# Column sections of an input projection, regrouped in the weight stream

**Profile.** One profiled execution on the slowest core, in us unless ns is written; L12 is line 12 of the kernel. 1 busy time (PEld: TensorE's weight loads), 2 busy tenths in 40 slices (PEclk: granted clock), 3 DMA queues, 4 the chain that ended last, 5 costly groups with the idle time before them and its releaser, 6 DMA issues.

```text
span 510.4 us, 5167 instructions; the slowest of 8 cores (508.3 to 510.4 us)
## 1 busy us (share of the span) xinstructions
PE 348.8 (68%) x2350; PEld 132.8 (26%) x2350; DVE 37.6 (7%) x82; ACT 34.6 (7%) x68; POOL 31.0 (6%) x79
## 2 busy tenths in 40 slices
PE   0787999968588878555794566666666666666654
PEld 0753445823265656100160110000000000001000
DVE  0230000333020001000020000000010000010000
ACT  3310003134000001000000000000000000000000
POOL 0785000100000000000000000000000000000000
PEclk9995999969789999756597555555555555556555
DMA  8999999999999999999999999999999999999991
GB/s 218 316 320 311 319 321 303 329 317 323 319 322 324 324 325 334 334 319 341 334 337 329 324 329 338 332 333 338 337 341 329 339 330 339 334 340 338 341 327 65
DMA packets 33480, 163.01 MB, mean 319 GB/s; under 512 B 2841, under 2 KB 3998, under 8 KB 21678
## 3 DMA queue, kind: packets, MB, share of 16 engines
q1 hardware_dynamic: 32976, 162.41, 96.7%
q10 hardware_dynamic: 482, 0.27, 0.3%
HBM read 162.41 MB, written 0.26 MB: 319 GB/s over the span
## 4 chain that ended last, share of the span: by engine, by line
issue 41%; DMA 39%; PE 12%; SPq 5%; ACT 1%; POOL 0%; DVE 0%; POOLq 0%
DMA ring<-w_in_dram 39%; PE bank L370 6%; SPq L298 5%; PE bank L322 4%; PE bank L518 1%; PE bank L359 1%; ACT row_all L613 0%; PE bank L416 0%; POOL stat L868 0%; ACT junk L620 0%; SPq L292 0%; DVE y_out L852 0%; PE bank L514 0%; POOLq L162 0%; POOL stat L933 0%
## 5 line engine op out<-in xcount | busy, mean ns | idle before, releaser
L322 PE MATMUL bank<-ring,h_own 128*32 128x256 f32 (+2 forms) x896 | 118.7, 649 | 63.4 <-DMA ring<-w_in_dram 63.3
L322 PEld LDWEIGHTS bank<-ring,h_own 128*32 128x32 f32 x896 | 24.1, 123 | 154.3 <-DMA ring<-w_in_dram 140.1
L322 PE MATMUL bank<-ring,h_all 128*32 128x256 f32 (+1 forms) x256 | 43.8, 813 | 27.1 <-DMA ring<-w_out_dram 15.9
L370 PE MATMUL bank<-ring,h_all 128*128 128x512 f32 x64 | 31.3, 646 | 2.0 <-DMA ring<-w_in_dram 2.0
L518 PE MATMUL bank<-h_all,ring 128*128 128x256 f32 x128 | 29.8, 386 | 0.0
L518 PEld LDWEIGHTS bank<-h_all,ring 128*128 128x128 f32 x128 | 23.7, 190 | 4.5 <-issue 1.6
L322 PEld LDWEIGHTS bank<-ring,h_all 128*32 128x32 f32 x256 | 8.4, 150 | 62.1 <-DMA ring<-w_out_dram 37.0
L322 PE MATMUL bank<-ring,ycT 128*32 128x512 f32 x64 | 15.5, 1061 | 9.4 <-DMA ring<-w_branch_dram 9.4
L322 PE MATMUL bank<-ring,yaT 128*32 128x512 f32 x64 | 15.5, 1060 | 8.7 <-DMA ring<-w_branch_dram 8.7
L342 PE MATMUL bank<-rstd_diag,x_tok 128*128 128x128 f32 x64 | 10.0, 334 | 16.1 <-DVE rstd_diag L693 16.1
L370 PEld LDWEIGHTS bank<-ring,h_all 128*128 128x128 f32 x64 | 12.9, 207 | 20.2 <-issue 20.2
(11 more groups left out here) (173 smaller groups left out, 189.2 us busy)
## 6 DMA issues: line engine op xcount, KB each, us to landing
ring<-w_in_dram SPq DMA_DIRECT2D x104, 1024.0 KB, 25.8
ring<-w_branch_dram SPq DMA_DIRECT2D x24, 1024.0 KB, 32.9
ring<-w_out_dram SPq DMA_DIRECT2D x16, 1024.0 KB, 32.0
ring<-mla_w_uq_dram SPq DMA_DIRECT2D x4, 768.0 KB, 17.3
x_tok<-x_dram SPq DMA_DIRECT2D x2, 1024.0 KB, 9.8
ring<-mla_w_ukT_dram SPq DMA_DIRECT2D x2, 1024.0 KB, 22.5
ring<-mla_w_uv_dram SPq DMA_DIRECT2D x2, 1024.0 KB, 24.9
ring<-pool_w_dram SPq DMA_DIRECT2D x1, 1024.0 KB, 22.9
```

Source lines behind the costliest of these rows:

```text
L322: last = mm(dst[group(j), 0:width], stationary(kt, j), w[:, t, j * width:(j + 1) * width], start=kt == 0 and not opened, stop=kt == n * kt ...
L370: last = mm(bank[tb], hT[:, kt, tb * P:(tb + 1) * P], w[:, t, :], start=kt == 0, stop=kt == KT - 1)
```

**Old kernel.**

- time, median of 3 runs: 509.56 us (508.18 to 511.25)
- profiled execution, span of the slowest core: 510.4 us (cores from 508.3 to 510.4)
- TensorE busy: 348.8 us, 68%
- VectorE, ScalarE, GpSimd busy: 37.6, 34.6, 31.0 us
- DMA: 163.01 MB, mean 319 GB/s over the span
- slots from w_in: 104 DMAs, 25.8 us from issue to landing (median)
- waits of the slot DMAs for TensorE to free a slot (L322): 93 times, 211.7 us

**Reference program.**

```
h = rmsnorm(x); proj = h @ w_in                     # (256, 2048) @ (2048, 13392)
c_q, c_kv, k_rope, z_a, u_b, z_b, q_c, k_c, v_c, gate_lr, z_c, gates = split(proj)
#   512  512   64   1024 1024 1024 512  512  1024   16     1024  3*2048  columns, in this order
y_a = mla(c_q, c_kv, k_rope) * silu(z_a)            # latent attention, 8 heads, chunk mask
y_b = pool(u_b) * silu(z_b)                         # windowed means, then a map of each group
y_c = gla(q_c, k_c, v_c, gate_lr) * silu(z_c)       # gated linear attention
p = [y_a @ w_branch[0], y_b @ w_branch[1], y_c @ w_branch[2]]
out = rmsnorm(x + sum(sigmoid(gates) * p) @ w_out)
```

**Modification.** Sections that are neighbours in `w_in` are streamed together: cq with ckv (two k-tiles in a slot), za with ub, zb with q and k, and v with zc (one k-tile in a slot each; v and zc have the 16 columns of gate_lr between them, which are streamed and not used). cqkv now comes first, then small; zc moves behind branch 1. The latent attention's steps stand between slots of zaub. Some PSUM banks are other ones, and the evictions follow the new order. The core of the diff:

```diff
-SLOT = 2048
+SLOT = 2 * WIDTH + G_RANK
 RING = 11
-SLOTS = {"za": (8, 2, WIDTH), "zb": (8, 2, WIDTH), "zc": (8, 2, WIDTH), "ub": (8, 2, WIDTH), "vc": (8, 2, WIDTH), "qk": (8, 2, 2 * LORA),
-         "ckv": (4, 4, LORA), "cq": (4, 4, LORA), "small": (1, KT, SMALL), "uq": (4, 1, HEADS * QW), "uk": (2, HEADS // 2, LORA),
-         "uv": (2, 2, WIDTH), "pool": (1, 2 * GROUPS, 256), "out": (16, 1, D)}
+SLOTS = {"cqkv": (8, 2, 2 * LORA), "small": (1, KT, SMALL), "zaub": (16, 1, 2 * WIDTH), "uq": (4, 1, HEADS * QW), "uk": (2, HEADS // 2, LORA),
+         "uv": (2, 2, WIDTH), "zbqk": (16, 1, WIDTH + 2 * LORA), "pool": (1, 2 * GROUPS, 256), "vczc": (16, 1, 2 * WIDTH + G_RANK),
+         "out": (16, 1, D)}
 for _n in range(3):
     SLOTS[f"gate{_n}"], SLOTS[f"branch{_n}"] = (16, 1, D), (8, 1, D)
 
@@ -73,16 +73,14 @@
     return [(name, k) for k in range(SLOTS[name][0])]
 
 
-def _mixed(name, other):
-
-    per = SLOTS[other][0] // SLOTS[name][0]
-    return [s for k, slot in enumerate(_all(name)) for s in (slot, *_all(other)[k * per:(k + 1) * per])]
-
-
-
-STREAM = (_all("za") + _mixed("ckv", "zb") + _all("small") + _all("cq") + _all("uq") + _all("uk") + _all("ub") + _all("uv")
-          + _all("pool") + _mixed("qk", "zc")
-          + [s for name in ("gate1", "branch1", "vc", "gate0", "branch0", "gate2", "branch2", "out") for s in _all(name)])
+def _some(name, first, end):
+    return [(name, k) for k in range(first, end)]
+
+
+
+STREAM = (_all("cqkv") + _all("small") + _some("zaub", 0, 5) + _all("uq") + _some("zaub", 5, 8) + _all("uk") + _some("zaub", 8, 16)
+          + _all("uv") + _some("zbqk", 0, 2) + _all("pool") + _some("zbqk", 2, 16)
+          + [s for name in ("gate1", "branch1", "vczc", "gate0", "branch0", "gate2", "branch2", "out") for s in _all(name)])
...
     source = {
-        "za": w_in_d[:, :, C_ZA:C_ZA + WIDTH], "zb": w_in_d[:, :, C_ZB:C_ZB + WIDTH], "zc": w_in_d[:, :, C_ZC:C_ZC + WIDTH],
-        "ub": w_in_d[:, :, C_UB:C_UB + WIDTH], "vc": w_in_d[:, :, C_VC:C_VC + WIDTH], "qk": w_in_d[:, :, C_QC:C_QC + WIDTH],
-        "ckv": w_in_d[:, :, C_KV:C_KV + LORA], "cq": w_in_d[:, :, C_Q:C_Q + LORA], "small": small_w,
+        "cqkv": w_in_d[:, :, C_Q:C_Q + 2 * LORA], "zaub": w_in_d[:, :, C_ZA:C_ZA + 2 * WIDTH],
+        "zbqk": w_in_d[:, :, C_ZB:C_ZB + WIDTH + 2 * LORA], "vczc": w_in_d[:, :, C_VC:C_VC + 2 * WIDTH + G_RANK], "small": small_w,
...
+            for k in range(SLOTS["cqkv"][0]):
+                w = slot("cqkv", k)
+                for t in range(SLOTS["cqkv"][1]):
+                    kt = k * SLOTS["cqkv"][1] + t
                     for tb in range(TB):
-                        last = mm(bank[tb], hT[:, kt, tb * P:(tb + 1) * P], w[:, t, :], start=kt == 0, stop=kt == KT - 1)
+                        mm(bank[tb], hT[:, kt, tb * P:(tb + 1) * P], w[:, t, LORA:2 * LORA], start=kt == 0, stop=kt == KT - 1)
+                    for j in range(G4):
+                        last = mm(bank[2][group(j), 0:P], h_own[:, kt, :], w[:, t, j * P:(j + 1) * P], start=kt == 0, stop=kt == KT - 1)
                 last.then_inc(slot_used, 1)
-                for m in range(2):
-                    project_slot("zb", 2 * k + m, bank[2], 256, own)
-                spread_rows(k)
-            spread_rows(4)
-
-
-            pe.wait_ge(zb_silu, 1)
+                if k < R_END // NCOL:
+                    spread_rows(k)
...
             w = slot("small", 0)
             for tb in range(TB):
                 for kt in range(KT):
-                    last = mm(bank[2][:, tb * SMALL:(tb + 1) * SMALL], hT[:, kt, tb * P:(tb + 1) * P], w[:, kt, :], start=kt == 0, stop=kt == KT - 1)
+                    last = mm(bank[3][:, tb * SMALL:(tb + 1) * SMALL], hT[:, kt, tb * P:(tb + 1) * P], w[:, kt, :], start=kt == 0, stop=kt == KT - 1)
             last.then_inc(slot_used, 1)
 
-            pe.wait_ge(rows_copied, R_END // NCOL)
-            project("cq", bank[3], P, own)
-
-
+            def zaub(first, end):
+
+                for kt in range(first, end):
+                    w = slot("zaub", kt)
+                    for j in range(G4):
+                        mm(bank[7][group(j), 0:256], h_own[:, kt, :], w[:, 0, j * 256:(j + 1) * 256], start=kt == 0, stop=kt == KT - 1)
+                    for j in range(G4):
+                        last = mm(bank[6][group(j), 0:256], poolT[:, kt, group(j)], w[:, 0, WIDTH + j * 256:WIDTH + (j + 1) * 256],
+                                  start=kt == 0, stop=kt == KT - 1)
+                    last.then_inc(slot_used, 1)
+
+            def zbqk(first, end):
+
+                for kt in range(first, end):
+                    w = slot("zbqk", kt)
+                    for j in range(G4):
+                        mm(bank[7][group(j), 0:256], h_own[:, kt, :], w[:, 0, j * 256:(j + 1) * 256], start=kt == 0, stop=kt == KT - 1)
+                    for h in range(G_HEADS):
+                        mm(bank[4][group(h), 0:G_DK], h_own[:, kt, :], w[:, 0, WIDTH + h * G_DK:WIDTH + (h + 1) * G_DK], start=kt == 0, stop=kt == KT - 1)
+                    for h in range(G_HEADS):
+                        last = mm(bank[K_BANKS[h]][:, 0:SEQ], w[:, 0, WIDTH + LORA + h * G_DK:WIDTH + LORA + (h + 1) * G_DK], hT[:, kt, :],
+                                  start=kt == 0, stop=kt == KT - 1)
+                    last.then_inc(slot_used, 1)
+
+
+            zaub(0, 2)
...
+            zaub(2, 3)
             pe.wait_ge(cq_done, 1)
...
+            zaub(3, 5)
             pe.wait_ge(cqT_done, 1)
-            project("uq", bank[3], 2 * QW, lambda kt, j: cqT[:, kt, :])
...
+            zaub(5, 7)
+            pe.wait_ge(ckvT_done, 2)
+            pe.wait_ge(q_done, 1)
             pe.wait_ge(q_rope_done, 2)
...
+            zaub(7, 8)
+            zaub(8, 10)
+            zaub(10, 11)
+            zaub(11, 14)
+            zaub(14, 15)
+            zaub(15, 16)
...
-            project("ub", bank[7], 256, lambda kt, j: poolT[:, kt, group(j)])
+            zbqk(0, 2)
+            zbqk(2, 16)
...
-            project("vc", bank[0], 256, lambda kt, j: glaT[:, kt, group(j)])
+            for kt in range(KT):
+                w = slot("vczc", kt)
+                for j in range(G4):
+                    mm(bank[0][group(j), 0:256], glaT[:, kt, group(j)], w[:, 0, j * 256:(j + 1) * 256], start=kt == 0, stop=kt == KT - 1)
+                for j in range(G4):
+                    last = mm(bank[7][group(j), 0:256], h_own[:, kt, :], w[:, 0, WIDTH + G_RANK + j * 256:WIDTH + G_RANK + (j + 1) * 256],
+                              start=kt == 0, stop=kt == KT - 1)
+                last.then_inc(slot_used, 1)
```

More of the change, by code:

```diff
@@ L282, in trunk_kernel @@
         GATE_BANK, BRANCH_BANK = (1, 5, 1), (2, 6, 2)
-        K_BANKS = (1, 3, 5, 6)
+        K_BANKS = (1, 3, 5, 0)
         GLA_BANKS = (0, 4, 7, 3)
@@ L352, in _ @@
                 last.then_inc(pool_mixed, 1)
-            pe.wait_ge(own_copied, 1)
-            project("za", bank[7], 256, own)
             def spread_rows(n):
                 mm(bank[3 + n], spread_in, row_in[:, n * NCOL:(n + 1) * NCOL], start=True, stop=True).then_inc(rows_spread, 1)
+            pe.wait_ge(own_copied, 1)
             pe.wait_ge(rows_landed, 32)
             pe.wait_ge(poolT_done, 4)
[L364 to L368, removed]
+            for k in range(SLOTS["cqkv"][0]):
+                w = slot("cqkv", k)
+                for t in range(SLOTS["cqkv"][1]):
+                    kt = k * SLOTS["cqkv"][1] + t
                     for tb in range(TB):
-                        last = mm(bank[tb], hT[:, kt, tb * P:(tb + 1) * P], w[:, t, :], start=kt == 0, stop=kt == KT - 1)
+                        mm(bank[tb], hT[:, kt, tb * P:(tb + 1) * P], w[:, t, LORA:2 * LORA], start=kt == 0, stop=kt == KT - 1)
+                    for j in range(G4):
+                        last = mm(bank[2][group(j), 0:P], h_own[:, kt, :], w[:, t, j * P:(j + 1) * P], start=kt == 0, stop=kt == KT - 1)
                 last.then_inc(slot_used, 1)
-                for m in range(2):
-                    project_slot("zb", 2 * k + m, bank[2], 256, own)
-                spread_rows(k)
-            spread_rows(4)
-            pe.wait_ge(zb_silu, 1)
+                if k < R_END // NCOL:
+                    spread_rows(k)
+            pe.wait_ge(rows_copied, R_END // NCOL)
             w = slot("small", 0)
@@ L393, in _ @@
                     for tb in range(TB):
-                        last = nc.tensor.transpose(bank[5 + n][:, (TB * m + tb) * P:(TB * m + tb + 1) * P],
+                        last = nc.tensor.transpose(bank[4 + n][:, (TB * m + tb) * P:(TB * m + tb + 1) * P],
                                                    c_tok[:, tb, (2 * n + m) * P:(2 * n + m + 1) * P], ident)
@@ L403, in _ @@
             for tb in range(TB):
-                mm(bank[4][0:ROPE, tb * P:(tb + 1) * P], k_rope[:, tb].rearrange("p s f -> p (s f)"), ident, start=True, stop=True)
```

(131 more changed lines are left out.)

**Effect.** The kernel now needs 1.7% more time.

The changed kernel takes 517.28 us (median of 4 runs, 516.77 to 518.52) beside 508.87 us for the kernel before on the same chip (4 runs, 507.76 to 511.25). The ratio is 1.017, with a 95% interval of 1.0132 to 1.0207: slower, where faster was forecast. The profiled execution has a span of 515.0 us on its slowest core.

The account below looks back on a forecast made before the run. The prediction took the weight stream to bound the kernel and summed -5.8 - 1 + 0.4 + 2.5 to about -4 us, giving 505.5 us, 8 times in 10 between 501 and 510.5.

Parts of the forecast that it names:

- What bounds the kernel: Whole kernel: the weight stream bounds it, so only the stream's rate and any stall of it can move the end.
- The gain of the long rows: 48 slots going from 4 KB to 8 KB rows: 0.12 us less each, 5.8 us less in all.
- unused columns: The 16 gate-rank columns streamed along with v and zc: 0.13 MB, 0.4 us more.
- 1 us for cq and ckv: Eight slots of c_q and c_kv going from 2 KB to 4 KB rows: one more microsecond gained, if worth as much per slot.
- 0.12 were forecast: Each slot going from 4 KB to 8 KB rows: 0.12 us less, from landings of 3.24 and 3.12 us.
- The stall: Early cq+ckv slots and small: the stream runs dry briefly as the ring nears full, 2 to 3 us lost.
- the other side: Early slots: ring full for most of 40 us, over 10 us lost, time 514 us; any slower outcome had 0.14.
- TensorE's time from the first cq+ckv slot to the end of small: Eight slots at about 4.1 us, then small at 7.37 us: 40 us, nine slots freed while over twelve could land.
- The row copies: Between the early cq+ckv slots: said to make a slot cost more than about 4.1 us, with no size given.
- the 2.5 us of the prediction: Early slots: the amount entered in the sum for the stream running dry, expected as 2 to 3 us.
- The ring recovers: After the early slots: later attention steps stand between slots of about 1 us of work, so the ring recovers; no size given.

**Why the prediction was wrong.**

**Main cause.** The change is slower because the weight stream runs dry between 55 and 90 us. The new order puts TensorE's dearest slots one behind the other, eight of cq+ckv at 4.54 to 5.59 us each and small at 7.37 us, while a slot lands in some 3.2 us; the ring is full, and the next transfers wait until TensorE frees a place. In that stretch the DMA engines of core 0 are busy 67% of the time and deliver 193 GB/s, those of the other cores 185 to 218. With twelve of the za+ub slots moved between the eight cq+ckv slots (so that most of the latent attention's steps follow one another again) and the rest of the change kept, the same stretch runs at 330 GB/s. The kernel then takes 507.67 us on a chip where the kernel before takes 513.55 us, 0.988 of it instead of 1.017: about 15 us.

**What bounds the kernel** was said rightly: the stream, so that only its rate and its stalls count. With those slots mixed, the DMA share is 0.99 or more in every stretch read from 12 to 480 us, although TensorE's attention steps wait in it for VectorE and ScalarE (3.4 us for q_rope alone).

**The gain of the long rows** was forecast as 5.8 us for 48 slots, less 0.4 us for unused columns, and 1 us for cq and ckv. It is there. With the stall removed, rows of 8 KB instead of two runs of 4 KB are worth 511.93 - 507.67 = 4.3 us, and the whole change in the order without the stall gains 0.0123 x 508.87 = 6.3 us; 6.4 us were forecast. That the sums agree so well is partly luck: the long rows gave less than their 5.4 us, and the 2 us beside them are not split between the rows of cq and ckv and the new order. In the changed kernel's trace a v+zc slot takes 3.175 us in the mean of the eight cores, where a slot of v took 3.257 us before; that is 0.08 us less, where 0.12 were forecast. The Trainium skill, "DMA: Bandwidth & Descriptors", section "How a descriptor splits into AXI transactions", says that a run which doesn't start on a 256-byte boundary fetches from the boundary below it. A row of w_in is 53,568 bytes, 209.25 x 256, so three rows in four would start off it if the first starts on one; as an estimate from that page, 4 KB runs need 16.75 transactions in the mean and 8 KB rows 32.75, 2.2% fewer for each byte. The measured 4.3 us, with the 0.4 us of unused columns that only the long rows fetch, are 3.0% of 48 slots at 3.24 us; the size is near, the mechanism is shown by no run here.

**The stall** is the term that failed. The prediction saw it, said that the stream runs dry "briefly, 2 to 3 us", and kept the full stall as the other side, at 514 us, with 0.14 for any slower outcome. It measured 14.5 us by the rates, (330 - 193) x 35 / 330, and about 15 us by the times. What was mis-sized:

- TensorE's time from the first cq+ckv slot to the end of small was put at 40 us. It is 48.9 us, from 29.97 to 78.88 us. A slot takes 4.54 us, not 4.1, and 5.59 us with a row copy (a matmul that spreads rows of small parameters over the partitions); five of the eight have one. The row copies were named in the prediction and left out of its sum; they are 5 x 1.05 = 5.2 of the 8.9 us. The rest is that a k-tile of ckv and one of cq, used in turn, take 2.27 us together, where 7.13 / 4 + 3.95 / 16 = 2.03 us were read from runs of one section; why stays open. The ring is full at the end of this stretch, so each of these 8.9 us is lost to the stream.
- Slots were counted as if all were alike. The ring hands out places, not bytes: four of the slots fetched in this stretch are w_uq's, of 768 instead of 1024 KB. They leave 4 x 0.26 = 1.05 MB unfetched, 3.2 us at 330 GB/s. This is worked out; no run isolates it.
- With the 2.5 us of the prediction these make 14.6 us. That this meets the measured 14.5 is partly luck: the 2.5 us were not worked out, and the slot of small, 640 KB, would add 1.2 us by the same count.

With half of the ckv matmuls left out and the order of the change kept, small ended at 65.0 instead of 78.9 us, the stretch from 55 to 90 us ran at 330 GB/s, and the kernel took 509.78 us, 0.992 of the kernel before on that chip. So the pace of TensorE starves the stream, not the order as such or the attention steps between the za+ub slots. Before the change, za's cheap slots came first and zb's lay between ckv's, so TensorE freed three slots (one of ckv, two of zb) in about 10 us, as fast as they landed.

**"The ring recovers"** was right: from 90 us on the DMA engines are busy all the time again (share 0.99, 318 GB/s from 90 to 95 us). But a stream that bounds the kernel can't give back what it lost, and the gain of the long rows behind it (some 6 us) is all that stands against 15 us.

**What to carry to other kernels.**

In a kernel bound by a weight stream through a ring, judge the order of the slots by one sum: at every point, TensorE's time for the slots so far against the landing time of the ones that must follow, with bytes and not slots counted for each ring place. Put dear slots between cheap ones, and never several in a row that together outlast the ring. Joining neighbouring columns into longer rows was worth 4.3 us for 48 slots here; what it brings should be timed with an order that doesn't stall.

**What was not expected of the hardware.**

The granted clock behaved differently for the same TensorE program. From 120 to 160 us, in the mixed order, it was 1.00 on all eight cores of the profiled run with 8 KB rows (core 5: TensorE busy 39.71 of 40.00 us). In the run with 4 KB rows it was 0.81 on all four cores of one die, between the levels of 1.2 and 2.4 GHz, and 0.97 to 1.00 on the other die. Cores 2 and 4 of that run:

```profile
120.00:160.00 40.00, 40.00 (x364) 25.97 (x368) 3.35 (x8) 4.05 (x9) 0.00 (x0) 0.81 0.98 317
120.00:160.00 40.00, 39.71 (x425) 26.70 (x425) 3.35 (x8) 4.32 (x11) 0.00 (x0) 1.00 0.98 320
```

On core 2 it reads 0.81 in each of the eight stretches of 5 us from 120 to 160 us, so it is no mix of a longer stretch at one level and one at the other. Why one die was granted less stays open. It does not explain what the 4 KB rows cost: in these 40 us the stream ran at 317 to 322 GB/s on that die and at 319 to 322 on the other, against 325 to 334 with 8 KB rows.

While the ring held the stream back, w_uq's transfers landed 5.3 us after their issue, where they took 17.3 us before the change. Here a short landing time was the sign of a starved stream, not of fast transfers.
